# Recurrence in a two-block network: norms by position, fewer half grains in the preparation, one more behind AK, the C powers earlier

## What was changed

The norm of kk and that of the result no longer have their sums spread by `ones_h` over 64 partitions at once: the sums by position stand in 8 columns, with positions on partitions; root and reciprocal work on those, VectorE spreads them over 64 columns each, and TensorE turns the four 128x128 squares back. The masked level-1 matrix is written to XT by VectorE straight from the bank, where GpSimd multiplied LT by the mask. The preparation weaves 13 half grains where it had 17, the first part of a unit 3 where it had 2 (behind AK), and the attention's second and third pair begin with 8 where they had 4. In the state-space branch the passes for c_powers and b_slots stand ahead of gelu_in, two half grains in, where they stood after three and five.

```diff
@@ rwkv_gpsimd
                 Q.tt(rr, rr, rw_pos, MUL).then_inc(*GR.step("r", l, j))
-                weave(Q, 4)
...
-                    weave(Q, 2)
+                    weave(Q, 3)
                     m3 = [P, HC, P]
                     Q.wait_ge(VR.after("LT", *u))
-                    Q.tt(XT, LT, bc(level1T, m3, 1), MUL).then_inc(*GR.step())
                     Q.wait_ge(GR.last())
                     Q.tt(XT, XT, bc(ident, m3, 1), ADD).then_inc(*GR.step("XT1", *u))
@@ rwkv_tensor (sync and scalar weave alike)
-                T.mm(b, ones_h, t1, True, True).then_inc(*PR.step("k_norm", l, j))
+                sums_by_position(T, b, t1).then_inc(*PR.step("k_norm", l, j))
...
-                weave(T, 6)
+                weave(T, 2)
+                turn_back(T, t1, VR.after("k_spread", l, j), "kk", "k_inverse", l, j)
+                weave(T, 4)
                 next(tail, None)
-                weave(T, 4)
@@ rwkv_products
-            batch(VR, ("AK", *u), lambda i, c: (kbd[:, i, :], abd[:, i, :]), beside=0)
+            batch(VR, ("AK", *u), lambda i, c: (kbd[:, i, :], abd[:, i, :]))
@@ new
+        def sums_by_position(T, b, a):
+            for i in range(QT):
+                m = T.mm(b[:, 2 * i:2 * i + 2], a[:, P * i:P * i + P], ones_h[:, 0:P:RW_N], True, True)
+            return m
+
+        def turn_back(T, a, ready, reader, name, l, j):
+            b, freed = side.take(VR, reader, l, j)
+            T.wait_ge(freed)
+            T.wait_ge(ready)
+            for i in range(QT):
+                t = T.tr(b[:, P * i:P * i + P], a[:, P * i:P * i + P], ident)
+            t.then_inc(*PR.step(name, l, j))
+
+        def spread_out(V, o, a):
+            return V.cp(o.rearrange("p (n c) -> p n c", c=RW_N), bc(a, [P, 2 * QT, RW_N], 2))
@@ norm_tensor
-                T.mm(b, ones_h, (yT, y2)[n], True, True).then_inc(*PR.step(name, l, j))
+            T.mm(b, ones_h, yT, True, True).then_inc(*PR.step("centre", l, j))
...
+            sums_by_position(T, b, y2).then_inc(*PR.step("spread", l, j))
...
+            turn_back(T, y2, VR.after("y_spread", l, j), "y_normed", "y_inverse", l, j)
@@ rwkv_vector
-                V.ts(t1, side.of("norm_floor", l, j), 1e-24, MAX).then_inc(*VR.step("norm_floor", l, j))
+                V.ts(k_root, side.of("norm_floor", l, j)[:, 0:2 * QT], 1e-24, MAX).then_inc(*VR.step("norm_floor", l, j))
                 next(tail, None)
                 weave(V, 2)
+                V.wait_ge(SR.after("k_root", l, j))
+                V.recip(k_root, k_root).then_inc(*VR.step("k_inverse", l, j))
+                V.wait_ge(VR.after("k_inverse", l, j))
+                spread_out(V, t1, k_root).then_inc(*VR.step("k_spread", l, j))
...
-                weave(V, 2)
-                V.wait_ge(SR.after("k_root", l, j))
-                V.recip(t1, t1).then_inc(*VR.step())
-                V.wait_ge(VR.last())
-                V.tt(kk, kk, t1, MUL).then_inc(*VR.step("kk", l, j))
-                weave(V, 2)
+                weave(V, 4)
+                V.wait_ge(PR.after("k_inverse", l, j))
+                V.tt(kk, kk, side.of("kk", l, j), MUL).then_inc(*VR.step("kk", l, j))
...
-                weave(V, 2)
                 blocks_vector(V, l, j, 0)
                 weave(V, 1)
                 next(tail, None)
                 weave(V, 1)
                 next(tail, None)
-                weave(V, 2)
@@ rwkv_takes_vector
-            V.tt(LT, bank("LT"), bc(strictT, m3, 1), MUL).then_inc(*VR.step("LT", *u))
+            V.tt(XT, bank("LT"), bc(level1T, m3, 1), MUL).then_inc(*VR.step("LT", *u))
             V.tt(Lm, bank("L"), bc(strict, m3, 1), MUL).then_inc(*VR.step("L", *u))
+            weave(V)
             V.tt(AK, bank("AK"), bc(strictT, m3, 1), MUL).then_inc(*VR.step("AK", *u))
@@ norm_vector, norm_aside
-            V.ts(y2, side.of("spread", l, j), 1.0 / RW_N, MUL, GN_EPS, ADD).then_inc(*VR.step("spread", l, j))
+            V.ts(y_root, side.of("spread", l, j)[:, 0:2 * QT], 1.0 / RW_N, MUL, GN_EPS, ADD).then_inc(*VR.step("spread", l, j))
             yield
+            V.wait_ge(SR.after("y_root", l, j))
+            V.recip(y_root, y_root).then_inc(*VR.step("y_inverse", l, j))
+            V.wait_ge(VR.after("y_inverse", l, j))
+            spread_out(V, y2, y_root).then_inc(*VR.step("y_spread", l, j))
+            yield
+            until(V, "rwgate", l, j)
+            V.wait_ge(PR.after("y_inverse", l, j))
+            V.wait_ge(VR.after("centre", l, j))
+            V.tt(yT, yT, side.of("y_normed", l, j), MUL).then_inc(*VR.step("y_normed", l, j))
...
-            for n in range(QT):
-                c = slice(P * n, P * n + P)
-                V.recip(y2[:, c], y2[:, c]).then_inc(*VR.step("y_inverse", l, j))
-                yield
-            V.wait_ge(VR.after("y_inverse", l, j))
-            V.tt(yT, yT, y2, MUL).then_inc(*VR.step("y_normed", l, j))
@@ rwkv_scalar
-                E.act(t1, t1, ACT.Sqrt).then_inc(*SR.step("k_root", l, j))
+                E.act(k_root, k_root, ACT.Sqrt).then_inc(*SR.step("k_root", l, j))
@@ attention of the first block
-        PAIR_FIRST = (5, 4, 4, 0)
+        PAIR_FIRST = (5, 8, 8, 0)
@@ ssm_vector, for each block b_
+                weave(V)
+                if b_ < NB:
...
+                    V.tt(c4, bc(C1, m4, 2), over_c(Ar[:, :, gs], J + 1), MUL).then_inc(*VR.step("C", b_))
+                    for part in b_slots:
+                        V.cp(part, bc(bb1[:, gs, :], [P, GB, J // 2, SG], 2)).then_inc(*VR.step("b_slots", b_))
+                weave(V)
+                if b_ < NB:
...
+                    V.tt(c4, c4, tp4, ADD).then_inc(*VR.step("C_powers", b_))
                 if tile >= 0:
...
                 weave(V, 3)
-                if b_ < NB:
-                    V.wait_ge(GR.after("kernel_zero"))
...
-                weave(V, 2)
-                if b_ < NB:
...
-                    own(V.tt(c4, bc(C1, m4, 2), over_c(Ar[:, :, gs], J + 1), MUL), "C", b_)
-                    V.tt(c4, c4, tp4, ADD).then_inc(*VR.step("C_powers", b_))
```

More of the change, by code:

```diff
@@ L372, in build @@
         (strictT, strict, inclT, level_all, level1T, reset, low, diff, rw_pos, rw_inv, rw_prev, kk, kx, vv, rr, t1, t2, cum,
-         blocks, tokens, states, ka_rest, rs_q) = views(
+         blocks, tokens, states, ka_rest, rs_q, k_root, y_root) = views(
             ("strictT", P), ("strict", P), ("inclT", C), ("level", 6, P), ("level1T", P), ("reset", NC, C), ("low", S), ("diff", S),
             ("pos", S), ("inv", S), ("prev", S), ("kk", S), ("kx", S), ("vv", S), ("rr", S), ("t1", S), ("t2", S), ("cum", S),
-            ("blocks", 4 * HC, P), ("tokens", 8 * HC, P), ("states", HC, P), ("ka_rest", 4), ("rs_q", S))
+            ("blocks", 4 * HC, P), ("tokens", 8 * HC, P), ("states", HC, P), ("ka_rest", 4), ("rs_q", S), ("k_root", 8), ("y_root", 8))
         abd, bbd, kbd, vbd = (blocks[:, HC * n:HC * n + HC, :] for n in range(4))
@@ L1096, in rwkv_sync @@
                 next(tail, None)
-                weave(Y, 4)
                 for half in range(2):
-                    weave(Y, 2)
+                    weave(Y, 3)
                     if (j, half) == (RWT - 1, 1):
@@ L1219, in rwkv_products @@
                 T.held_free = SR.after("y", l, j)
-        def norm_tensor(T, l, j):
[L1222 to L1225, removed]
-                T.mm(b, ones_h, (yT, y2)[n], True, True).then_inc(*PR.step(name, l, j))
-                yield
+        def sums_by_position(T, b, a):
[11 more added lines that the diff above has]
+            return V.cp(o.rearrange("p (n c) -> p n c", c=RW_N), bc(a, [P, 2 * QT, RW_N], 2))
+        def norm_tensor(T, l, j):
+            b, freed = side.take(VR, "centre", l, j)
+            T.wait_ge(freed)
+            T.wait_ge(SR.after("y", l, j))
+            T.mm(b, ones_h, yT, True, True).then_inc(*PR.step("centre", l, j))
+            yield
+            b, freed = side.take(VR, "spread", l, j)
+            T.wait_ge(freed)
+            T.wait_ge(SR.after("y_square", l, j))
+            sums_by_position(T, b, y2).then_inc(*PR.step("spread", l, j))
+            yield
             yield
             until(T, "rwgate", l, j)
+            turn_back(T, y2, VR.after("y_spread", l, j), "y_normed", "y_inverse", l, j)
             yield
@@ L1371, in norm_vector @@
             V.wait_ge(PR.after("spread", l, j))
-            V.ts(y2, side.of("spread", l, j), 1.0 / RW_N, MUL, GN_EPS, ADD).then_inc(*VR.step("spread", l, j))
+            V.ts(y_root, side.of("spread", l, j)[:, 0:2 * QT], 1.0 / RW_N, MUL, GN_EPS, ADD).then_inc(*VR.step("spread", l, j))
             yield
+            V.wait_ge(SR.after("y_root", l, j))
+            V.recip(y_root, y_root).then_inc(*VR.step("y_inverse", l, j))
+            V.wait_ge(VR.after("y_inverse", l, j))
+            spread_out(V, y2, y_root).then_inc(*VR.step("y_spread", l, j))
+            yield
+            until(V, "rwgate", l, j)
+            V.wait_ge(PR.after("y_inverse", l, j))
```

(38 more changed lines are left out.)

## The computation

```python
kk = (k * k_k).reshape(B, S, 8, 64)
kk = kk / jnp.maximum(jnp.linalg.norm(kk, axis=-1, keepdims=True), 1e-12)
k = k * (1 + (a - 1) * k_a)
def step(state, inp):                       # y = _rwkv7_scan(r, decay, k, v, -kk, kk * a)
    r_t, w_t, k_t, v_t, a_t, b_t = inp
    sa = jnp.einsum('bhvk,bhk->bhv', state, a_t)
    state = state * w_t[:, :, None, :] + sa[..., None] * b_t[:, :, None, :] + v_t[..., None] * k_t[:, :, None, :]
    return state, jnp.einsum('bhvk,bhk->bhv', state, r_t)
ym = jnp.mean(yf, -1, keepdims=True)
yv = jnp.mean(jnp.square(yf - ym), -1, keepdims=True)
y = (yf - ym) * lax.rsqrt(yv + RWKV_GN_EPS)
y = y * gn_g + gn_b + jnp.sum(r * k * r_k, axis=-1, keepdims=True) * v
...
_, _, xs_re, xs_im = lax.associative_scan(combine, (a_re, a_im, bu_re, bu_im), axis=1)   # state-space branch
y = einsum('bsgp,gcp->bsgc', xs_re, c_re) - einsum('bsgp,gcp->bsgc', xs_im, c_im)
```

## Where the time went without the edit

| | us |
|---|---|
| time, median of 3 runs | 3900.3 (3898.36 to 3903.43) |
| profiled execution: its own time / span | 3895.53 / 3894.0 |
| PE busy | 3748.9 (96%) |
| DVE busy | 1941.2 (50%) |
| ACT busy | 1371.2 (35%) |
| POOL busy | 353.7 (9%) |
| PE's waits, 200 to 700 us (most of the first layer's recurrence) | 25.3 |
| PE's waits, 1200 to 1800 us (the second layer's recurrence) | 33.0 |
| mean granted TensorE clock | 0.993 |

### Its profile

How to read it: one execution, slowest core, us unless ns; L and a number is a source line. 1 busy time by engine, 2 the same in 40 slices (tenths; PEclk the granted TensorE clock), 3 DMA queues, 4 the chain that set the end, 5 groups by cost and what they waited for, 6 DMA issues and landing times.

```text
span 3894.0 us, 45003 instructions
## 1 busy us (share of the span) xinstructions
PE 3748.9 (96%) x18372; PEld 2976.7 (76%) x18372; DVE 1941.2 (50%) x3381; ACT 1371.2 (35%) x2514; POOL 353.7 (9%) x363
## 2 busy tenths in 40 slices
PE   8999999999998999999999998999999999999999
PEld 6878778666786878778666786777878777787887
DVE  5453554433546453554333666557844444544432
ACT  4232332333325232332333433332233444443322
POOL 2211112000221211112000230000000000000000
PEclk9999999999999999999999999999999999999999
DMA  3111112211221111111211223633333333234433
GB/s 144 57 56 49 61 44 66 65 60 49 76 100 65 55 55 55 56 53 60 71 54 44 79 94 123 146 102 109 116 108 107 129 113 104 84 120 153 134 135 116
DMA packets 89742, 337.49 MB, mean 87 GB/s; under 512 B 25664, under 2 KB 26048, under 8 KB 57920
## 3 DMA queue, kind: packets, MB, share of 16 engines
q1 hardware_dynamic: 89536, 334.61, 26.0%
HBM read 303.12 MB, written 31.46 MB: 86 GB/s over the span
## 4 chain that ended last, share of the span: by engine, by line
PE 87%; DVE 8%; ACT 3%; DMA 1%; issue 1%; SPq 0%; ACTq 0%; DVEq 0%
PE bank L151 86%; DVE weights_lo L159 2%; PE bank L154 1%; DVE mix L159 1%; ACT weights_hi L192 1%; DVE t L176 1%; DVE c_powers L159 1%; ACT L192 0%; DVE blocks L167 0%; DMA ld_bc<-in_bc 0%; DVE xlo L159 0%; ACT wide_tmp L192 0%; DVE mix L176 0%; DVE blocks L159 0%; DVE BP L159 0%
## 5 line engine op out<-in xcount | busy, mean ns | idle before, releaser
L151 PE MATMUL bank<-xhi,weights_hi 128*128 128x512 f32 x3072 | 1282.6, 418 | 58.4 <-DVE weights_lo L159 33.6
L159 DVE TENSOR_TENSOR weights_lo<-weights,weights_hi 128x512 fp32r<-128x512 f32 x976 | 694.7, 715 | 1125.7 <-ACT weights_hi L192 1120.7
L151 PE MATMUL bank<-xhi,weights_lo 128*128 128x512 f32 x3072 | 1205.8, 393 | 0.0
L151 PE MATMUL bank<-xlo,weights_hi 128*128 128x512 f32 x3072 | 1201.3, 391 | 0.0
L192 ACT ACTIVATE weights_hi<-weights 128x512 fp32r<-128x512 f32 x976 | 608.9, 627 | 1054.5 <-PE bank L151 1050.8
L151 PEld LDWEIGHTS bank<-xhi,weights_hi 128*128 128x128 f32 x3072 | 581.9, 189 | 195.6 <-issue 49.6
L151 PEld LDWEIGHTS bank<-xhi,weights_lo 128*128 128x128 f32 x3072 | 578.0, 188 | 128.5
L151 PEld LDWEIGHTS bank<-xlo,weights_hi 128*128 128x128 f32 x3072 | 581.5, 189 | 103.0 <-issue 7.7
L151 PEld LDWEIGHTS bank<-mix 128*128 128x128 f32 x1792 | 232.9, 191 | 38.1 <-ACT mix L192 14.5
L151 PE MATMUL bank<-mix 128*128 128x128 f32 x1792 | 237.4, 275 | 12.8 <-ACT mix L192 10.4
L151 PE MATMUL bank<-mix_hi,weights_hi 128*128 128x512 f32 x512 | 205.6, 402 | 8.3 <-DVE mix_lo L159 6.9
(11 more groups left out here) (388 smaller groups left out, 4174.2 us busy)
## 6 DMA issues: line engine op xcount, KB each, us to landing
weights<-in_wide SPq DMA_DIRECT2D x244, 1024.0 KB, 4.9
blocks<-in_narrow SPq DMA_DIRECT2D x20, 512.0 KB, 3.8
spill<-cos SPq DMA_DIRECT2D x36, 256.0 KB, 2.0
spill<-sin SPq DMA_DIRECT2D x36, 256.0 KB, 2.0
head<-spill SPq DMA_DIRECT2D x32, 256.0 KB, 3.8
gate<-spill SPq DMA_DIRECT2D x32, 256.0 KB, 2.7
x_scratch<-mix SPq DMA_DIRECT2D x16, 256.0 KB, 5.5
ld_bc<-in_bc SPq DMA_DIRECT2D x16, 256.0 KB, 3.0
```

Source lines behind the costliest of these rows:

```text
L151: return Nothing() if self.e is None else self.e.matmul(o, lhsT, rhs, start=start, stop=stop)
L159: return Nothing() if self.e is None else self.e.tensor_tensor(o, a, b, op)
```

## Expected

TensorE was taken to bound the kernel, busy for 3748.9 of 3894.0 us; -17 us (recurrences), -13 us (state-space waits) and +9 us (TensorE work) gave -21 us, so 3879 us, range 3858 to 3900 us.

## Timing with the edit

New time over old: 1.0116, so slower.

The changed kernel takes 3944.8 us (median, 3943.0 to 3950.7) where the kernel before takes 3900.5 us beside it: the ratio is 1.0116 with a 95% interval of 1.0098 to 1.0133, slower by about 44 us. The forecast was 3879 us, faster.

A forecast was written before the change was run, and what follows sets the result against it.

The forecast's parts named there:

- the two nearly cancel in the preparation: In the pair's preparation, 5.3 us of VectorE freed per pair and TensorE arriving 5.6 us earlier were to nearly offset each other.
- 5.3 us of freed VectorE time: Per pair: a 3.34 us reciprocal and four totalling 3.77 us go, tiny reciprocals and broadcast copies of 1.8 us replace them.
- 5.6 us of TensorE work taken away: Four half grains leave the preparation, six matmuls and some 1.4 us each, so TensorE arrives 5.6 us earlier.
- Half grains are only moved, so they cost nothing by themselves: Half grains moved from the pair's preparation to later places cost nothing; what counts is whether engines behind them keep up.
- The other side: Norm's longer chain not covered by 13 half grains, TensorE idles 4 us more in 8 preparations: about 3912 us; slower 0.10.
- the 17 us of gain over both recurrences: In both recurrences, 17 of 58 us of TensorE's waits were to go.
- The likeliest case: Whole kernel: a sum of -21 us, so 3879 us; chance of faster 0.76.
- The waits for c_powers: State-space stage: passes three half grains earlier take away 13 us, some weights_lo waits included; c_powers waits were 18.2 us.
- The work added on TensorE: Eight short products and four turns replace a 512-wide ones_h product: 1.5 against 1.0 us, sixteen times, about +9 us.

## Review

### Why the prediction was wrong

**The main cause.** Moving the wide half grains out of the pair's preparation, and into the attention, is what made the kernel slower; the rest of the change makes it faster. With only the half grains moved, and the old norms, XT and state-space stage, the kernel took 3988.7 us against 3898.5, 90 us more. With all of the change except that the preparation has 17 half grains, all ahead of the turn of y, and the attention 4 and 4 as before, it took 3867.6 us, 31 us less. The two together, the change, took 3944.8 us, 44 us less than with the half grains alone moved.

The same by stages, us in each of the two layers (profiled executions):

| kernel | recurrence | attention | state-space |
|---|---|---|---|
| before | 686.7 and 686.8 | 213.2 and 213.3 | 512.7 |
| only the half grains moved | 717.5 and 714.1 | 229.3 and 230.9 | 513.9 |
| the change | 708.8 and 709.5 | 227.0 and 226.9 | 489.4 |
| the change, 4 and 4 in the attention | 709.0 and 709.6 | 217.8 and 217.9 | 489.1 |
| the change, 17 with four behind the turn of y, 8 and 8 | 703.4 and 702.8 | 231.0 and 231.2 | 489.8 |
| the change, 17 all ahead of the turn of y, 4 and 4 | 680.5 and 680.6 | 217.4 and 217.4 | 489.9 |

(Recurrence: from the first sum for kk to the first product with mask_short, which opens the attention's heads. Attention: from there to the last such product. State-space: from the first product with WM to the first turning of head.) So the change cost 45 us in the recurrences and 27 us in the attention, and gained 23 us in the state-space stage.

**The step that failed: "the two nearly cancel in the preparation".** The forecast set 5.3 us of freed VectorE time against 5.6 us of TensorE work taken away. That holds only if VectorE's busy time is what the preparation lasts. It isn't: the chain runs from engine to engine, and VectorE stands idle in it (busy for 21.0 of the 29.3 us below in the changed kernel, for 22.7 of 27.9 us before). From the sum for kk to the turning of the blocks, third pair of the first layer:

| kernel | half grains beside it | us |
|---|---|---|
| before | 15 | 27.9 (393.27 to 421.17) |
| the change | 11 | 29.3 (396.87 to 426.18) |
| before, only the half grains moved | 11 | 29.8 (405.40 to 435.22) |
| the change with 17 ahead of the turn of y, 4 and 4 | 15 | 25.7 (392.05 to 417.75) |

(Two of the 17 or 13 stand ahead of the sum.) The preparation doesn't get shorter when TensorE has 5.6 us less to do beside it. With the old norms and only the half grains moved, the bonus product starts 26.4 us after the sum for kk where it started 26.8 us after it before, and TensorE now waits 4.57 us for it. In the changed kernel the four half grains must be done elsewhere, and the time they filled is idle: 6.5 to 6.7 us in each of six pairs in the wait for the turning back of y.

The shorter norm brought kk no earlier in the changed kernel: it starts 19.7 us after the sum (416.56 less 396.87), where it started 20.0 us after it before (413.27 less 393.27). The change put kk behind four half grains of VectorE's program, and VectorE waited there 3.63 us for ScalarE with kk's operand ready. Four half grains alone don't do that: in the kernel with 17 all ahead of the turn of y, kk stands behind four as well and starts 16.7 us after the sum (408.72 less 392.05), since other half grains of the list fall on that place and none needs a late copy of ScalarE's. Moving half grains thus also changes which of them lie beside the chain. But this wait isn't what makes TensorE wait for the turn of y: it is missing in the last pair of each layer, where TensorE waits 6.73 us all the same. In these traces each engine works through its own program in order. The Trainium skill says so of VectorE, ScalarE and GpSimd ("PSUM — Partial Sum Buffer", Engine vs sequencer instructions: their queues are strict FIFO); the trace agrees, with kk behind other work for some 6.5 us (410.0 to 416.56) while its operand lay ready.

**The place counts at least as much as the number.** With 17 half grains, but the four restored ones behind the turn of y (and 8 and 8 kept in the attention), the kernel still took 3941.8 us and waited 40.5 us for the turn; the recurrences were 12 us shorter than in the change (703.4 and 702.8 against 708.8 and 709.5). With the four ahead of the turn they were another 45 us shorter (680.5 and 680.6), and the wait was 8.2 us. (The 4 and 4 in the attention leave the recurrences as they are: 709.0 and 709.6 us with them alone.) So of the 57 us, taken in this order, the number brought 12 and the place 45. With 13, and kk moved ahead of VectorE's four half grains, it took 3926.5 us: the turn's wait went and 3.3 to 4.3 us a pair of it came back as a wait for weights_lo. With 13, and the y factors made first, it took 3945.8 us: the wait went over to the bonus product and the blocks, 17.3 and 14.9 us. With 13 there is no order of the three tried that repays the four half grains.

**"Half grains are only moved, so they cost nothing by themselves": wrong at the other end too.** The attention's two middle pairs took eight half grains more per layer, and the preparation and the units of the last pair left it only two more (four not woven in the preparation, less one in each unit); so the last heads of the layer stood without wide work, waiting for ScalarE's copies (ACT states, 13.5 us in 18; the kernel before has no such wait in its list). With 4 and 4 alone put back the kernel took 3925.7 us, 19 us less, and 18 us less by the attention's two stages. Of the 77 us between the change and its repaired form (17 all ahead of the turn of y, 4 and 4), 19 are thus the attention's distribution; the other 58 are the preparation's. The repaired form isn't free of this either: it weaves one half grain more in each unit, so by the program its attention has two fewer than before; it still waits 13.6 us for these copies, and the attention is 4 us a layer longer than before (217.4 against 213.2).

**The clock was left out.** The forecast reckoned in waits alone. About the end of a wait of 6.5 us and behind it TensorE had half its clock, 1.2 GHz, for 6.7 us, and the turn of four tiles took 1.11 us where that for kk took 0.60. Over the whole span the mean granted clock fell from 0.993 to 0.984: 0.007 times 3894 is 27 us of clock not granted before, 0.016 times 3944 is 63 us after; part of it falls into idle time and costs nothing. TensorE's busy time grew by 25.0 us, and the repaired form, with all the same products and a clock of 0.992, is busy for 3755.0 us, 6 us more than before; so by this estimate some 19 of the 25 us are the clock, not work. The Trainium skill describes this drop ("TensorE: Matmul & The Clock Gate", The HAM clock gate): an idle TensorE falls to half rate. The trace agrees: 0.50 in the 6.7 us about and behind the wait, 1.00 again after it.

**The other side was named, and too cheap.** The sentence on the strongest way to the other side had this very mechanism (13 half grains don't cover the chain, kk comes late) at 4 us in each of 8 preparations and 3912 us. It was 6.5 to 6.7 us in six of them and 2.4 in two, 44 us where it had 32, and the time was 33 us above its 3912. It had kept the 17 us of gain over both recurrences, and it had neither the clock behind each wait nor the attention's end. The likeliest case left the mechanism out altogether, since the cancelling in the preparation had been taken for granted.

**What was right.** The waits for c_powers: 13 us were taken away in the forecast, 17.5 went (18.2 to 0.7), and the state-space stage is 23 us shorter (684.9 to 661.9), weights_lo included. The work added on TensorE: a product of 512 columns with ones_h takes 1.02 us, the sums by position 0.95 and four turns 0.60, so 0.5 us sixteen times, 8.5 us by the rows against 9 in the forecast; TensorE's busy time in the repaired form grew by 6 us, at a nearly equal clock. VectorE was freed of 52 us, more than the forecast's 5.3 us in each of eight preparations (42 us).

**The gain of 17 us over both recurrences did not come:** the recurrences were 45 us longer. In the repaired form they are 12 us shorter than before (680.5 and 680.6 against 686.7 and 686.8), for the norms, XT and the half grain behind AK together; the attention gives back 8 us of it. By the profiled executions its gain is 25 us (3894.0 to 3868.9), nearly all of it the state-space stage's (512.7 to 489.9); the medians are 31 us apart, since the profiled execution of the repaired form was 3 us slower than its median and that of the kernel before 3 us faster. No run did one of the three alone, so what each is worth stays open.

### What to carry to other kernels

Filler is independent work put beside a chain of dependent steps, as the half grains are here. It is worth the length of the chain, not the busy time of the engine that carries it; take some away only after the chain has become shorter in the trace, measured from its first to its last instruction. Look then at where in each engine's program the filler stands: it covers a wait only if it is ahead of the wait, and on the engine that carries the chain it should not keep back what is ready. Moving it also changes which piece of it lies beside which step, and so what an engine may wait for. And filler is a fixed supply: what one stage takes early, the last one goes without, where the wait and the lower clock behind it are both paid.

### What the hardware showed unexpectedly

The clock multiplies such waits. With only the half grains moved, and exactly the same products as before, TensorE was busy 44.4 us longer (3793.3 against 3748.9) and idle 48.8 us longer (193.9 against 145.1); its mean clock was 0.976 against 0.993. Nearly half of what the missing filler cost was paid as clock. And the low clock comes also without a long wait: with 17 half grains in the preparation and 8 and 8 in the attention, TensorE was busy for 27.17 of 35 us at the layer's end, its longest wait there 2.3 us, and the mean clock over these 35 us was 0.64: still 0.99 from 985 to 990 us, and 0.50 from 990 to 1015 us.
